# Layer norm statistics on ScalarE, VectorE's order around them, and packed low-rank products in a decoder step

### Which function is being tuned?

```python
def layer_norm(x, g, b):
    mu = x.mean(-1, keepdims=True)
    var = jnp.square(x - mu).mean(-1, keepdims=True)
    return (x - mu) * lax.rsqrt(var + LN_EPS) * g + b

# time mixing: x_r, x_w, x_k, x_v, x_a, x_g = h + (h_prev - h) * mu[i]
r, k, v = xr @ w_rkv[0], xk @ w_rkv[1], xv @ w_rkv[2]        # 1024 x 1024 each
w_low = jnp.tanh(xw @ w1) @ w2                               # 1024 x 64, 64 x 1024
a_low = (xa @ a1) @ a2                                       # 1024 x 64, 64 x 1024
g     = jax.nn.sigmoid(xg @ g1) @ g2                         # 1024 x 160, 160 x 1024

# end of a sub-layer, four times
x = layer_norm(DN_ALPHA * x + gate * f, ln_g, ln_b)
```

### What does the change do?

In mix, the first products of w and a are written for the two column halves of the array, one slice of 344 at a time, and their second products read weights and inputs on the two halves of the rows. The outputs of w are copied by ScalarE, those of a by VectorE, slice by slice, from a ring of eight banks into two SBUF buffers each. The last 32 columns of g1 are multiplied for four chunks of the depth at four column groups, the four partial sums are added by a product with a stacked identity `fold`, and the last 32 rows of g2 are multiplied for three slices at three row groups. In post and combine, the statistics `bn_stats`, `bn_aggr` and the epsilon on VectorE give way to two passes of ScalarE with `accum_out` (sum, then squares around the mean); the normalisation goes into the two passes that apply gain and bias. In post, VectorE does parts of the tile three ahead between the residual and the wait for the deviation; ScalarE and GpSimd take that tile's work earlier in a turn. In combine, the turn has two stages in place of three.

```diff
--- before.py
+++ after.py
-        ada = A.sb("ada", [NC, 2 * D])
         mod = A.sb("mod", [P, 2, KC, NC])
         hT = A.sb("hT", [P, KC, 1 + NT])
         xx = A.sb("xx", [P, KC, NT])
         ident, mix, x, xs, sh0, mu, wr = F.ident, F.mix, F.x, F.xs, F.sh0, F.mu, F.wr
         w1 = A.sb("w1", [P, KC, 160])
         w2 = A.sb("w2", [P, D])
-        g2b = A.sb("g2b", [32, D])
+        g2a = A.sb("g2a", [P, D])
+        g2b = A.sb("g2b", [P, D])
         hid = A.sb("hid", [P, NT])
-        hid2 = A.sb("hid2", [32, NT])
-        ev = A.sb("ev", [P, 2, NT])
+        ev = A.sb("ev", [P, 4, NT])
+        fold = A.sb("fold", [P, 4, 32])
+        ada = ev[0:NC].rearrange("p a n -> p (a n)")[:, 0:2 * D]
+        part, hid2 = xx[:, 0, :], xx[:, 1, :]
         z = A.sb("z", [P, D])
         ps = [A.ps(f"ps{i}", [P, 3, 512]) for i in range(2)]
...
-                    sp.dma_start(w2[0:min(wid, P), :], T[a2][0:min(wid, P), :]).then_inc(s_w2, 16)
-                    if wid > P:
-                        sp.dma_start(g2b[:], T[a2][P:wid, :]).then_inc(s_w2, 16)
-            def outputs():
-                for m in range(3):
-                    for o in range(KC):
-                        yield G_R + 8 * m + o, m, o
-                for g0, first, m in ((G_W, 1, 3), (G_A, 1, 4), (G_G, 2, 5)):
-                    for o in range(KC):
-                        yield g0 + first + o, m, o
+                for x, (a1, a2) in enumerate((("rwkv_w1", "rwkv_w2"), ("rwkv_a1", "rwkv_a2"))):
+                    h = slice(64 * x, 64 * x + 64)
+                    sp.dma_start(w1[:, :, h], T[a1].rearrange("(k p) n -> p k n", p=P)).then_inc(s_w1, 16)
+                    sp.dma_start(w2[h, :], T[a2]).then_inc(s_w2, 16)
+                sp.dma_start(g2a[:], T["rwkv_g2"][0:P, :]).then_inc(s_w2, 16)
+                for x in range(3):
+                    sp.dma_start(g2b[32 * x:32 * x + 32, :], T["rwkv_g2"][P:160, :]).then_inc(s_w2, 16)
+                sp.wait_ge(s_f, 1)
+                sp.dma_start(w1[:], T["rwkv_g1"].rearrange("(k p) n -> p k n", p=P)).then_inc(s_w1, 16)
             @block.gpsimd
             def _(pool):
...
+                    pool.dma_start(T["proj_d"][3, r, :], ev[:, o % 2]).then_inc(s_evf[o % 2], 16)
+                    pool.wait_ge(s_ae, 3 * (o + 1))
+                    pool.dma_start(T["proj_d"][4, r, :], ev[:, 2 + o % 2]).then_inc(s_evf[2 + o % 2], 16)
+                for o in range(KC):
+                    pool.wait_ge(s_ge, o + 1)
+                    pool.dma_start(T["proj_d"][5, o * P:(o + 1) * P, :], ev[:, o % 2]).then_inc(s_evf[o % 2], 16)
                 pool.wait_ge(s_cp, 16 * (3 + len(zeroed)))
                 pool.wait_ge(s_st, 32)
-                pool.wait_ge(s_evf[0], 16 * 24)
...
                         mixed(m, row, k)
+                dve.wait_ge(s_f, 1)
+                ready = 0
+                for n in range(NSL):
+                    o, x = divmod(n, 3)
+                    if n in (0, 12, 23):
+                        mixed(5, 5, ready)
+                        ready += 1
+                    if x == 0 and o >= 2:
+                        dve.wait_ge(s_evf[2 + o % 2], 16 * (o // 2))
+                    dve.wait_ge(s_wa, n + 1)
+                    dve.tensor_copy(ev[:, 2 + o % 2, x * SL:(x + 1) * SL], bank[2 * (n % 4) + 1][:, 0:SL]).then_inc(s_ae, 1)
+                for k in range(ready, KC):
+                    mixed(5, 5, k)
+                dve.wait_ge(s_f, 2)
+                dve.tensor_copy(part.rearrange("p (s n) -> p s n", s=3), ps[1][:, :, 0:SL]).then_inc(s_gp, 1)
             @block.tensor
             def _(pe):
...
-                for n, (g0, _, _, wid, _, m) in enumerate(LORA):
-                    pe.wait_ge(s_mx, KC * (m + 1))
-                    pe.wait_ge(s_w1, 16 * (n + 1))
-                    g = g0
-                    for lo in range(0, wid, P):
-                        hi = min(wid, lo + P)
-                        group(g, [(w1[:, k, lo:hi], mix[:, m % 2, k, :]) for k in range(KC)], rows=hi - lo)
-                        g += 1
-                    pe.wait_ge(s_w2, 16 * (n + 1) + 16 * (wid > P))
-                    pe.wait_ge(s_e, g + 2)
-                    r = min(wid, P)
-                    for o in range(KC):
-                        c = slice(o * P, (o + 1) * P)
-                        parts = [(w2[0:r, c], hid[0:r, :])]
-                        if wid > P:
-                            parts.append((g2b[:, c], hid2[:]))
-                        group(g + o, parts)
+                sl = lambda v, b3: v[:, b3 * SL:(b3 + 1) * SL]
+                pe.wait_ge(s_w1, 32)
+                pe.wait_ge(s_e, NRKV + 1)
+                for k in range(KC):
+                    pe.wait_ge(s_mx, KC * 4 + k + 1)
+                    for b3 in range(3):
+                        for a in range(2):
+                            ins = pe.matmul(bank[b3][64 * a:64 * a + 64, 0:SL], w1[:, k, 64 * a:64 * a + 64], sl(mix[:, 1 - a, k, :], b3),
+                                            start=(k == 0), stop=(k == KC - 1))
+                ins.then_inc(s_f, 1)
+                pe.wait_ge(s_w2, 16 * 6)
+                pe.wait_ge(s_e, NRKV + 2)
+                pe.wait_ge(s_hid, 2)
+                for n in range(NSL):
+                    o, b3 = divmod(n, 3)
+                    if n >= 4:
+                        pe.wait_ge(s_we, n - 3)
+                        pe.wait_ge(s_ae, n - 3)
+                    for a in range(2):
+                        h = slice(64 * a, 64 * a + 64)
+                        ins = pe.matmul(bank[2 * (n % 4) + a][:, 0:SL], w2[h, o * P:(o + 1) * P], sl(hid[h, :], b3), start=True, stop=True)
+                    ins.then_inc(s_wa, 1)
+                pe.wait_ge(s_w1, 48)
+                pe.wait_ge(s_we, NSL)
+                pe.wait_ge(s_ae, NSL)
+                for k in range(KC):
+                    pe.wait_ge(s_mx, KC * 5 + k + 1)
+                    for b3 in range(3):
+                        pe.matmul(bank[b3][:, 0:SL], w1[:, k, 0:P], sl(mix[:, 1, k, :], b3), start=(k == 0), stop=(k == KC - 1))
+                    if k % 4 == 3:
+                        for b3 in range(3):
+                            for a in range(4):
+                                kk = k - 3 + a
+                                ins = pe.matmul(bank[3 + b3][32 * a:32 * a + 32, 0:SL], w1[:, kk, P:160], sl(mix[:, 1, kk, :], b3),
+                                                start=(k == 3), stop=(k == KC - 1))
+                ins.then_inc(s_f, 1)
+                pe.wait_ge(s_fd, 1)
+                pe.wait_ge(s_gp, 1)
+                for b3 in range(3):
+                    ins = pe.matmul(bank[3 + b3][:, 0:SL], fold[:].rearrange("p a j -> p (a j)"), sl(part, b3), start=True, stop=True)
+                ins.then_inc(s_gs, 1)
+                pe.wait_ge(s_gh, 1)
+                for o in range(KC):
+                    c = slice(o * P, (o + 1) * P)
+                    if o == 1:
+                        pe.wait_ge(s_gh, 2)
+                    if o >= 2:
+                        pe.wait_ge(s_ge, o - 1)
+                    for b3 in range(3):
+                        pe.matmul(bank[3 * (o % 2) + b3][:, 0:SL], g2a[:, c], sl(hid, b3), start=True, stop=False)
+                    if o == 0:
+                        pe.wait_ge(s_gh, 2)
+                    for b3 in range(3):
+                        h = slice(32 * b3, 32 * b3 + 32)
+                        ins = pe.matmul(bank[3 * (o % 2) + b3][:, 0:SL], g2b[h, c], sl(hid2[h, :], b3), start=False, stop=True)
+                    ins.then_inc(s_g2, 1)
             @block.scalar
...
-                    act.wait_ge(s_g, g + 1)
-                    if g in stored:
-                        n = stored[g]
-                        if n >= 2:
-                            act.wait_ge(s_evf[n % 2], 16 * (n // 2))
-                        dst, rows, f = ev[:, n % 2], P, ACT.Copy
-                    else:
-                        f, dst, rows = funcs[g]
-                        dst = dst[0:rows, :]
-                    act.activation(dst.rearrange("p (s n) -> p s n", s=3), ps[g % 2][0:rows, :, 0:SL], f).then_inc(s_e, 1)
+                three = lambda v: v.rearrange("p (s n) -> p s n", s=3)
+                act.wait_ge(s_sh, 1)
+                for n in range(NRKV):
+                    act.wait_ge(s_g, n + 1)
+                    if n >= 2:
+                        act.wait_ge(s_evf[n % 2], 16 * (n // 2))
+                    act.activation(three(ev[:, n % 2]), ps[n % 2][:, :, 0:SL], ACT.Copy).then_inc(s_e, 1)
+                act.wait_ge(s_f, 1)
+                act.activation(three(hid[0:64, :]), ps[0][0:64, :, 0:SL], ACT.Tanh).then_inc(s_hid, 1)
+                act.activation(three(hid[64:P, :]), ps[0][64:P, :, 0:SL], ACT.Copy).then_inc(s_hid, 1)
+                for n in range(NSL):
+                    o, x = divmod(n, 3)
+                    if x == 0:
+                        act.wait_ge(s_evf[o % 2], 16 * (NRKV // 2 + o // 2))
```

(132 more changed lines are left out.)

81 lines of the change are left out of this document (38 added, 43 removed).

### What did one profiled run look like?

How to read it: one execution, slowest core, us unless ns; L and a number is a source line. 1 busy time by engine, 2 the same in 40 slices (tenths; PEclk the granted TensorE clock), 3 DMA queues, 4 the chain that set the end, 5 groups by cost and what they waited for, 6 DMA issues and landing times. The chain is left out here.

```text
span 4032.4 us, 71373 instructions
## 1 busy us (share of the span) xinstructions
PE 3333.9 (83%) x27000; PEld 1934.7 (48%) x27001; DVE 1586.6 (39%) x3166; ACT 1017.3 (25%) x1600; POOL 644.6 (16%) x502
## 2 busy tenths in 40 slices
PE   5599996799897593899997499996995875999864
PEld 1266653688887352333332246665984441333321
DVE  0210010576777585222222732002764853222226
ACT  0100021322321220344332100113662212433322
POOL 0000001332323023000000100000861321000001
PEclk8799987899998796999998789998997977999987
DMA  9754422112111636799996632216745446999995
GB/s 397 272 214 171 169 91 90 66 41 70 49 41 42 223 123 253 269 360 398 399 397 262 259 84 73 73 68 119 189 144 171 143 179 237 390 399 398 396 349 205
DMA packets 366497, 833.86 MB, mean 207 GB/s; under 512 B 35614, under 2 KB 123952, under 8 KB 360521
## 3 DMA queue, kind: packets, MB, share of 16 engines
q1 hardware_dynamic: 276876, 485.28, 35.4%
q0 software_dynamic: 61968, 244.44, 15.5%
q10 hardware_dynamic: 27408, 100.66, 6.4%
HBM read 667.97 MB, written 166.56 MB: 207 GB/s over the span
## 5 line engine op out<-in xcount | busy, mean ns | idle before, releaser
L2090 PE MATMUL moe_ps_h<-experts_w_in,moe_xT 128*64 x1472 | 656.2, 603 | 74.1 <-DVE moe_lane L2234 51.6
L2093 PE MATMUL moe_ps_h<-moe_lane,moe_xT 128*64 128x512 f32 x1472 | 656.4, 603 | 0.0
L2090 PEld LDWEIGHTS moe_ps_h<-experts_w_in,moe_xT 128*64 128x64 f32 x1472 | 199.4, 139 | 488.0 <-issue 488.0
L2090 PE MATMUL moe_ps_y<-experts_w_out,moe_hT 128*64 x768 | 344.3, 602 | 18.7 <-ACT moe_lane L2168 18.7
L2093 PE MATMUL moe_ps_y<-moe_lane,moe_hT 128*64 128x512 f32 x768 | 344.3, 602 | 0.0
L2168 ACT ACTIVATE moe_lane<-experts_w_in 128x1024 f32 x190 | 200.0, 1055 | 562.4 <-SPq L2005 222.2
L2688 PE MATMUL qkv_ps<-qkv_hh,projections_wr 128*128 128x352 f32 (+1 forms) x1152 | 336.4, 454 | 2.6 <-DVE projections_x L2621 2.6
L451 PE MATMUL mix_ps<-first_mix,first_wr 128*128 128x344 f32 x1152 | 333.4, 452 | 0.9 <-ACT mix_hT L487 0.9
L2234 DVE COPY moe_lane<-experts_w_in 128x1024 f32 x190 | 130.4, 696 | 441.9 <-SPq L2005 200.6
L2688 PEld LDWEIGHTS qkv_ps<-qkv_hh,projections_wr 128*128 128x128 f32 x1152 | 219.1, 191 | 116.5 <-DVE projections_x L2621 2.8
L451 PEld LDWEIGHTS mix_ps<-first_mix,first_wr 128*128 128x128 f32 x1152 | 218.8, 190 | 115.1 <-ACT mix_hT L487 1.1
(11 more groups left out here) (414 smaller groups left out, 5466.2 us busy)
## 6 DMA issues: line engine op xcount, KB each, us to landing
experts_w_in<-in_moe_w_in_dram SPq DMA_DIRECT2D x116, 2048.0 KB, 22.4
experts_w_out<-in_moe_w_out_dram POOLq DMA_DIRECT2D x58, 2048.0 KB, 13.9
ada_w<-in_ada_w_dram SPq DMA_DIRECT2D x32, 1536.0 KB, 21.6
moe_X<-t_xs_d ACTq DMA_DIRECT2D x52, 512.0 KB
t_proj_d<-mix_ev POOLq DMA_DIRECT2D x48, 516.0 KB
experts_w_in<-in_moe_w_in_dram ACTq DMA_DIRECT2D x6, 4096.0 KB, 13.7
t_ysl_d<-moe_y ACTq DMA_DIRECT2D x48, 512.0 KB, 7.3
wkv_raw<-t_proj_d SPq DMA_DIRECT2D x40, 516.0 KB
```

The costliest lines, as they stand in the source:

```text
L2090: ins = pe.matmul(out[column(0), half], lhsT[:, k, column(0)], rhs, start=start and i == 0, stop=stop and i == 1)
L2093: ins = pe.matmul(out[column(1), half], lhsT[:, k, column(1)], lane[:, q % LANE, i], start=start and i == 0, stop=stop and i == 1)
```

### What were the times without the change?

| what | us |
|---|---|
| three timed runs | 4024.27, 4030.71, 4031.95 |
| the profiled execution, its time | 4034.16 |
| its span | 4032.4 |
| TensorE / VectorE / ScalarE / GpSimd busy | 3333.9 / 1586.6 / 1017.3 / 644.6 |
| mix: ScalarE's first copy of an r, k, v group starts, its last copy of a g group starts | 206.3, 672.0 |
| mix: ScalarE's first and last copy of a first low-rank product (`hid`) start | 539.5, 640.0 |
| post: first and last output product's residual multiply start, of both layers | 1387.1, 3289.4 |
| experts: last VectorE step of routing to the start of combine's first gather or product, layer 0 (1593.7 to 2232.2) and layer 1 (3341.9 to 3950.5) | 638.5, 608.6 |
| experts: the four matmul groups of the two lanes (`ps_h` 656.4 and 656.2, `ps_y` 344.3 and 344.3), summed | 2001.2 |
| last combine: first and last `comb_Y` multiply start | 3967.8, 4017.6 |

### Faster or slower?

Run time went down by 1.1%.

The changed kernel takes 3982.78 us (median of four runs, 3976.93 to 3993.13), the kernel before 4027.49 us in the same comparison. The ratio is 0.9891 with an interval of 0.9863 to 0.992, so the kernel is 1.1% faster, 45 us. The profiled execution took 3988.53 us, its span is 3986.9 us.

What follows compares the result with a forecast made beforehand. TensorE or its feeding was taken to bound mix, and a VectorE loop combine. Mix 55, combine 25 and post 5 us sum to 85 us less, so 3946 us, between 3915 and 3980 in 8 cases of 10.

Steps and rivals of the forecast that it cites:

- Mix: 55 us less was forecast: Low-rank products in mix: from some 148 us to 93 us, so 55 us less.
- The argument that products on different parts of the array run side by side: Mix: 192 slice products need about 113 slots of the same length, as the experts' two lanes overlap in the trace.
- 5 more that the forecast set aside for a lower clock: Mix: 5 us for a lower clock, included in the 93 us sum.
- Combine: 25 us less for both was forecast: Combine, a VectorE loop: tiles 0 to 8 and the end give 13 us, both layers 25.
- the 5.3 forecast: Combine: tile to tile from 6.86 to about 5.3 us, four VectorE passes of 1.23 and little else staying.
- The forecast's condition: Combine: the 25 us for both layers come if gathers keep up.
- Post: 5 us less was forecast: Post, both layers: 5 us less; in layer 0 TensorE is busy nearly throughout and VectorE's 2 us are off the path.
- the earlier mixing: Post, layer 1: may mend TensorE's waits for VectorE at some tiles and its falling clock; within post's 5 us.
- The way to a slower end that was named: No overlap in mix and ScalarE's statistics delaying post 3 us a tile: post loses 54, time 4060 us; slower 0.03.
- The other half of that case: Mix: array halves do not overlap in these small products, so mix gains nothing; part of the 4060 us case.

### Why was the prediction right about the direction and wrong about the size?

The forecast was 3946 us with a range of 3915 to 3980; 3982.8 was measured, outside the range. The direction was right, the gain a little over half of what was forecast (45 us for 85). Between the two profiled executions 39.5 us of the 85 are missing: post is 31.3 us worse than forecast and attend, which was not in the sum, 11.4; the other stages nearly cancel.

**The main cause of the shortfall** is the new order of work in post. VectorE does part of the tile three ahead before this tile's residual: the mixing weights in layer 1, the variance in layer 0. Both need ScalarE's exponentials or squares, which stand in ScalarE's list behind its copy of the router's logits of the tile before, and that copy hangs on the last tile's norm, GpSimd's modulation and the router's product. In the turns that it binds, the first ones of each layer, this closed loop takes 21 to 22 us in layer 0 and 24.7 in layer 1, where a turn was 18.7 to 20.3 and 20.3 to 20.6. With the old post phase put back the kernel took 3955.2 us, with only the old order put back 3961.4, and with only the statistics put back on VectorE 3982.8, the changed kernel's time. So by the medians the order costs 21.3 us with the statistics on ScalarE and 27.6 with them on VectorE, while the statistics cost 6.2 us in the old order and nothing in the new one: the loop hides them. The two post stages of the traces give 16.4 and 27.5 us for the order, 10.3 and -0.8 for the statistics. Order means the lists of VectorE, ScalarE and GpSimd together. With everything else left as changed, moving the mixing weights of layer 1 alone behind the residual gave 11.4 us by the medians and 9.3 in that layer's trace, against 9.8 there for all of the order. No run moved the variance of layer 0 alone; for that layer the cause is read from one timeline and from the 6.6 us that the old order gave back.

**Mix: 55 us less was forecast, 58.2 was measured.** The argument that products on different parts of the array run side by side held: the first products of w and a went from 30.1 to 14.1 us of busy time for the same records, the second ones from 41.7 to 17.3, these in part at a higher clock (for w 0.57 before, 1.00 after). The pieces came out as 15.6 us for the first products (from 525.4), 2.4 for tanh and copy, 24 for the second ones, 21 for g's first, 3 for its partial sums and sigmoids, and 23 for its outputs, against 15, 4, 23, 19, 6 and 21 in the forecast's sum, which are 89 us against 88, and 5 more that the forecast set aside for a lower clock. The second products are bound by stores as foreseen: the DMA share was 0.86 and 331 GB/s there, against 0.33 before, while TensorE was busy 14.4 us of 19.6.

**Combine: 25 us less for both was forecast, 10.1 and 12.7 were measured**, the second with the routing and experts of its layer in it. The total of combine itself came out nearly right (10.1 and 14.3 us), by errors that cancel. The turn from tile to tile fell from 6.86 to 4.97 us in both layers, below the 5.3 forecast, but the forecast counted it for every tile: the first two turns took 8.6 us together before, not 13.7, and take 9.5 now. From the first tile's multiply to the last's, layer 1 went from 49.8 to 39.3 us and layer 0 from 49.7 to 41.8. One turn of layer 0 took 7.45 us: VectorE waited 2.4 us for products that TensorE began after 3.1 us of standing still. The forecast's condition was that the gathers keep up, and the DMA share was 1.03 with 379 GB/s then, but it was 0.94 with 354 GB/s before too, and what TensorE waited for the trace does not say.

**Post: 5 us less was forecast, 26.3 more was measured (8.3 and 18.0).** This is the step that failed: the path through post. The forecast took it that in layer 0 VectorE is off the path because TensorE is busy nearly all of a turn, and that in layer 1 the earlier mixing helps. It priced the work that leaves VectorE. It did not follow, for each operation that the new order puts ahead of the residual, which engine feeds it and behind what that engine's list has it. TensorE's busy share was no shield: it stands in the same loop, and once the norm comes later, it pauses for GpSimd's modulated rows, 3.2 us in two places in layer 0 and 10.5 in five in layer 1, up to the affinities of the first eight tiles; in the same stretches there was none in the kernel before and none with the old order put back. Its clock is lower too: from 3107 to 3180 us of the changed kernel it was 0.84 against 0.92 in a like stretch before, and the router's sixteen small product records took up to 3.6 us in layer 1 in place of 2.0 to 2.3.

**The way to a slower end that was named**, ScalarE's statistics of 3.5 us holding up GpSimd and the router, had the right path and the wrong cause. The path through norm, modulation and router is what stretched, but the kernel without these statistics, new order kept, was no faster (3982.8 us). The other half of that case, that the halves of the array would not overlap, did not come.

Attend lost 11.4 us in the profiled execution at a clock of 0.50, with no line of it changed, and in none of seven other profiles; the cause stays open. This moves the size too: two of the four timed runs, at 3977 us, lie inside the range, two outside. Without that fall of the clock the profiled execution would have been near 3977 us, and the gain still some 30 us short of the forecast. That the median lies outside the range, by 3 us, is thus in part chance; the error of post is not.

### What carries over to other kernels?

Before work is moved into a gap, list for each operation what it waits for, and where the engine that makes this stands in its own list: an operation put ahead of a critical one hands its own wait to it. Such a move can close a loop over several engines, and then time freed on one of them may have no effect, as with the statistics here. Test the order and the removal of work apart, since here the one cost 16 to 21 us and the other 6 to 10, and together they looked like one change.

### What did the runs show of the hardware?

- A load of ScalarE's function table takes 1.28 us, and nothing more is seen around it: the copy of the logits ends at 3128.06, the load runs from 3128.08, and the exponentials start at 3129.38. At the switch to the root in the turn before the reading of the accumulator ends at 3112.80, the load starts at 3112.82, and the root at 3114.11. The Trainium skill, "ScalarE: Activation LUTs", section "What ACT_TABLE_LOAD costs", gives the same 1283 ns for the load and adds a drain of about 1380 ns; these rows show no such drain, and the measurement decides.
- An activation with a sum costs one more short instruction: the pass of 1.06 us (plain) or 1.15 us (squares with a bias) is followed by 0.19 us for reading the accumulator, as at 1354.17 and 1355.14 us of the changed kernel.
- TensorE's granted clock can fall to the lower level for 20 us in the midst of dense work: 0.50 from 2858 to 2868 us with the engine busy 10.0 us of 10, after a pause of 1.5 us. Of eight profiles one showed it, at a cost of 11 us. Four of the others had pauses of 0.7 to 1.0 us in that place and kept clock 1.00.
